# Causal differential attention in passes of 256 query columns, with scores computed two steps ahead

## The diff under test

A prompt head is walked twice, once for each half of the block's 512 query columns. A pass has 2 accumulators per map, in two banks, so that three pairs of banks are left for scores instead of two. The score matmuls run two steps ahead of the exp instead of one. Own keys that lie wholly before a pass are a full step ("full"). The head's closing work is done per pass, on half the columns. The sample streams keep their steps and also run two steps ahead.

```diff
-            OACC = PS[:, 2048:4096].rearrange("p (m t c) -> p m t c", m=2, t=4, c=256)
-            slots = {0: blk.pop("hist0") if "hist0" in blk else hist_load(0)}
-            fin_i = 0
+            OACC = PS[:, 3072:4096].rearrange("p (m t c) -> p m t c", m=2, t=2, c=256)
+            obk = [bBK[6], bBK[7]]
+            slots = {0: blk.pop("hist0") if "hist0" in blk else hist_load_inst(L, *insts[0])}
+            state = {"fin": 0, "yb": False, "sti": 0}
...
+            LA = 2
+
+            def run_pass(h, g, sl, qts_pass, c_base, kts, last_of_head):
...
-                def qk(kt, sbk):
+                def qk(kt):
+                    sbk = (state["sti"] % 3) * 2
+                    state["sti"] += 1
                     STB = PS[:, sbk * 512:sbk * 512 + 1024].rearrange("p (m c) -> p m c", m=2)
                     for m in range(2):
-                        op("pe", "matmul", out=STB[kt["kp0"]:kt["kp0"] + kt["nk"], m, kt["c0"]:kt["c1"]], lhsT=kt["K"](m), rhs=QT[m * 64:(m + 1) * 64, h, kt["c0"]:kt["c1"]], start=True, stop=True,
+                        op("pe", "matmul", out=STB[kt["kp0"]:kt["kp0"] + kt["nk"], m, kt["c0"] - c_base:kt["c1"] - c_base],
+                           lhsT=kt["K"](m), rhs=QT[m * 64:(m + 1) * 64, h, kt["c0"]:kt["c1"]], start=True, stop=True,
                            reads=kt["rb"] + [bQT[h]], writes=[bBK[sbk + m]])
-                    return STB
+                    return sbk, STB
...
-                        if (j + 1) * 128 < N:
-                            pieces.append((0, 128, (j + 1) * 128, N))
+                        if (j + 1) * 128 < kt["c1"]:
+                            pieces.append((0, 128, (j + 1) * 128, kt["c1"]))
                         pieces.append((0, 64, j * 128, (j + 1) * 128))
                         pieces.append((64, 128, j * 128 + 64, (j + 1) * 128))
...
                     for pi_, (a0, a1, c0, c1) in enumerate(pieces):
-                        op("act", "activation", out=Pt[a0:a1, :, c0:c1], in_=STB[a0:a1, :, c0:c1], func=AF.Exp, scale=0.125,
+                        op("act", "activation", out=Pt[a0:a1, :, c0:c1], in_=STB[a0:a1, :, c0 - c_base:c1 - c_base], func=AF.Exp, scale=0.125,
...
-                            bankid = 4 + m * 2 + qt // 2
-                            key = (bankid, qp0)
+                            bankid = 6 + m
...
                             if g["causal"]:
-                                o_ap = OACC[0:128, m, qt, 0:129]
+                                o_ap = OACC[0:128, m, qt - qts_pass[0], 0:129]
                                 l_ap = Pt[kt["kp0"]:kt["kp0"] + kt["nk"], m, qt * 128:(qt + 1) * 128]
...
-                sbks = [0, 2]
-                cur = qk(kts[0], sbks[0])
+                q = []
+                for i in range(min(LA, len(kts))):
+                    q.append(qk(kts[i]))
                 for i, kt in enumerate(kts):
-                    nxt = None
-                    if i + 1 < len(kts):
-                        nxt = qk(kts[i + 1], sbks[(i + 1) % 2])
-                    Pt, pb = ex(kt, sbks[i % 2], cur)
+                    if i + LA < len(kts):
+                        q.append(qk(kts[i + LA]))
+                    sbk, STB = q.pop(0)
+                    Pt, pb = ex(kt, sbk, STB)
                     pv(kt, Pt, pb, i == len(kts) - 1)
-                    cur = nxt
                     if pending and (i == 2 or i == len(kts) - 1):
                         pending.pop(0)()
...
+                fi = state["fin"] % 2
+                state["fin"] += 1
+                nq_ = len(qts_pass)
+                qt0 = qts_pass[0]
+                if var == 0:
+                    op("dve", "tensor_copy", out=OS[fi][:, :, 0:nq_, :], in_=OACC[:, :, 0:nq_, 0:129], reads=obk, writes=[bOS[fi]])
...
+                def fin_rest(h=h, fi=fi, nq_=nq_, qt0=qt0):
+                    op("dve", "reciprocal", out=RL[:, :, 0:nq_], in_=OS[fi][:, :, 0:nq_, 128], reads=[bOS[fi]], writes=[bRL])
+                    op("dve", "tensor_tensor", out=OS[fi][:, :, 0:nq_, 0:128], in0=OS[fi][:, :, 0:nq_, 0:128],
+                       in1=RL[:, :, 0:nq_].unsqueeze(3).to_broadcast([128, 2, nq_, 128]), op=ALU.mult, reads=[bRL], writes=[bOS[fi]])
+                    op("dve", "scalar_tensor_tensor", out=OA1[:, 0:nq_, :], in0=OS[fi][:, 1, 0:nq_, 0:128], scalar=NLAM[:, L:L + 1],
...
+                    for qi in range(nq_):
+                        op("act", "activation", out=OS[fi][:, 1, qi, 0:128], in_=OA1[:, qi, :], func=AF.Square, accum_out=SSO[:, h, qt0 + qi:qt0 + qi + 1],
...
+                    rsqrt(SSO[:, h, qt0:qt0 + nq_], RSO[:, h, qt0:qt0 + nq_], None, 1.0 / 128, EPS, [bSSOh[h]], [bSSOh[h]])
+                    for qi in range(nq_):
+                        qt = qt0 + qi
+                        first = not state["yb"]
+                        state["yb"] = True
+                        op("dve", "scalar_tensor_tensor", out=YB[:, qt, h * 128:(h + 1) * 128], in0=OA1[:, qi, :], scalar=RSO[:, h, qt:qt + 1],
+                           in1=GZ[:, qt, h * 128:(h + 1) * 128], op0=ALU.mult, op1=ALU.mult,
...
+                if g["causal"]:
+                    for qh in range(nt // 2):
+                        c_lo, c_hi = qh * 256, qh * 256 + 256
+                        qts_pass = [2 * qh, 2 * qh + 1]
+                        kts = []
+                        for i in range(nh):
+                            kts.append(dict(kind="hist", K=lambda m, i=i: KH[sl][m * 64:(m + 1) * 64, i * 128:(i + 1) * 128],
+                                            V=VH[sl][:, i, :], kp0=0, nk=128, c0=c_lo, c1=c_hi, rb=[bKH[sl]], rvb=[bVH[sl]], qts=qts_pass))
+                        for j in range(2 * qh + 2):
+                            if (j + 1) * 128 <= c_lo:
+                                kts.append(dict(kind="full", K=lambda m, j=j: KT[m * 64:(m + 1) * 64, h, j * 128:(j + 1) * 128],
+                                                V=VA[:, h, j, :], kp0=0, nk=128, c0=c_lo, c1=c_hi, rb=[bKT], rvb=[bVA[j]], qts=qts_pass))
+                            else:
+                                kts.append(dict(kind="diag", j=j, K=lambda m, j=j: KT[m * 64:(m + 1) * 64, h, j * 128:(j + 1) * 128],
+                                                V=VA[:, h, j, :], kp0=0, nk=128, c0=j * 128, c1=c_hi, rb=[bKT], rvb=[bVA[j]],
+                                                qts=[qt for qt in qts_pass if qt >= j]))
+                        run_pass(h, g, sl, qts_pass, c_lo, kts, True)
+                else:
+                    kts = []
+                    qc0, nq = g["qc0"], g["nq"]
+                    for i in range(nh):
+                        kts.append(dict(kind="hist", K=lambda m, i=i: KH[sl][m * 64:(m + 1) * 64, i * 128:(i + 1) * 128],
+                                        V=VH[sl][:, i, :], kp0=0, nk=128, c0=qc0, c1=qc0 + nq, rb=[bKH[sl]], rvb=[bVH[sl]], qts=[0]))
+                    k0, nk = g["cur"]
+                    kts.append(dict(kind="cur", K=lambda m, k0=k0, nk=nk: KT[m * 64:(m + 1) * 64, h, k0:k0 + nk],
+                                    V=VA[k0:k0 + nk, h, 0, :], kp0=k0, nk=nk, c0=qc0, c1=qc0 + nq, rb=[bKT], rvb=[bVA[0]], qts=[0]))
+                    run_pass(h, g, sl, [0], 0, kts, g is blk["groups"][-1])
```

More of the change, by code:

```diff
@@ L487, in attention @@
             nt = blk["nt"]
-            N = nt * 128
             var = blk["var"]
@@ L493, in attention @@
                     insts.append((h, g))
[L495 to L508, removed]
@@ L510, in attention @@
-            OACC = PS[:, 2048:4096].rearrange("p (m t c) -> p m t c", m=2, t=4, c=256)
-            slots = {0: blk.pop("hist0") if "hist0" in blk else hist_load(0)}
-            fin_i = 0
-            pending = []
[L514 to L534, removed]
@@ L541, in qk @@
                            reads=kt["rb"] + [bQT[h]], writes=[bBK[sbk + m]])
-                    return STB
+                    return sbk, STB
                 def ex(kt, sbk, STB):
-                    r0, r1 = kt["kp0"], kt["kp0"] + kt["nk"]
                     if kt["kind"] == "diag":
@@ L557, in ex @@
                         Pt, pb = PT[pi], bPT[pi]
-                        pieces = [(r0, r1, kt["c0"], kt["c1"])]
+                        pieces = [(kt["kp0"], kt["kp0"] + kt["nk"], kt["c0"], kt["c1"])]
                     for pi_, (a0, a1, c0, c1) in enumerate(pieces):
-                        op("act", "activation", out=Pt[a0:a1, :, c0:c1], in_=STB[a0:a1, :, c0:c1], func=AF.Exp, scale=0.125,
+                        op("act", "activation", out=Pt[a0:a1, :, c0:c1], in_=STB[a0:a1, :, c0 - c_base:c1 - c_base], func=AF.Exp, scale=0.125,
                            reads=[bBK[sbk], bBK[sbk + 1]], writes=[pb] if pi_ == 0 else [], adds=[] if pi_ == 0 else [pb])
@@ L566, in pv @@
                         for m in range(2):
-                            bankid = 4 + m * 2 + qt // 2
-                            key = (bankid, qp0)
+                            bankid = 6 + m
```

(28 more changed lines are left out.)

## The computation

```python
def diff_attn_core(q, k, v, lam, mask):
    scale = HEAD_DIM ** -0.5                    # HEAD_DIM = 64
    s = jnp.einsum('bqhjd,bkhjd->bhjqk', q, k).astype(jnp.float32) * scale   # j: 2 maps
    if mask is not None:
        s = jnp.where(mask[None, None, None], s, jnp.float32(-1e30))
    p = jax.nn.softmax(s, axis=-1)
    a = p[:, :, 0] - lam * p[:, :, 1]
    return jnp.einsum('bhqk,bkhe->bqhe', a.astype(v.dtype), v)
# prompt: mask = (kpos // 64) <= (qpos // 64); sample: no mask
# behind it, in each layer
    o = rmsnorm(o, attn_norm_g) * (1.0 - lam_init)
    y_b = jax.nn.silu(b_z) * o.reshape(B, L, D_B)
    merged = jax.nn.sigmoid(g_a) * (y_a @ w_pa) + jax.nn.sigmoid(g_b) * (y_b @ w_pb)
    x = x + merged @ w_out
```

## The kernel as it stood

| | |
|---|---|
| measured time, median of 2 runs | 8203.15 us (8168.97 to 8237.32) |
| the profiled execution: time, span of its slowest core | 7770.75 us, 7769.2 us |
| spans of the 8 cores | 7719.2 to 7769.2 us |
| mean granted TensorE clock, share of full speed | 0.858 to 0.864 |
| TensorE matmul busy | 5711.6 us (74%) |
| ScalarE busy | 3638.7 us (47%) |
| VectorE busy | 2491.4 us (32%) |
| chain that ended last, by engine | PE 46%, ACT 21%, DMA 11%, DVE 11%, issue 9% |

### Profiler output for the unedited kernel

The page is one execution under the profiler, slowest core; times in us unless marked ns, Lnnn a source line. Parts: engine busy times, 40 slices in busy tenths (PEclk is TensorE's granted clock), DMA queues, the critical chain, the costliest instruction groups (busy, mean ns, idle before and its releaser), DMA issues.

```text
span 7769.2 us, 118587 instructions; the slowest of 8 cores (7719.2 to 7769.2 us)
## 1 busy us (share of the span) xinstructions
PE 5711.6 (74%) x39897; PEld 2968.8 (38%) x40192; DVE 2491.4 (32%) x6281; ACT 3638.7 (47%) x6430; POOL 574.5 (7%) x502
## 2 busy tenths in 40 slices
PE   1756487767867787687868778687787687887667
PEld 0323243334433444343433434334344244444333
DVE  2252434433433343424233242231321411412222
ACT  0232243426252727265452845528548268276333
POOL 0101001100100010100001010010000100100000
PEclk9868688888998899798988999889899799999665
DMA  5969433352425141532425123251241430411552
GB/s 93 216 124 211 111 125 105 103 161 70 159 63 181 51 156 54 141 110 79 136 68 176 57 83 125 69 176 54 72 146 39 133 122 35 150 68 39 193 185 88
DMA packets 318307, 879.70 MB, mean 113 GB/s; under 512 B 87826, under 2 KB 188306, under 8 KB 262420
## 3 DMA queue, kind: packets, MB, share of 16 engines
q1 hardware_dynamic: 192532, 788.20, 29.8%
q0 software_dynamic: 125184, 83.90, 8.6%
HBM read 754.86 MB, written 201.05 MB: 123 GB/s over the span
## 4 chain that ended last, share of the span: by engine, by line
PE 46%; ACT 21%; DMA 11%; DVE 11%; issue 9%; POOL 1%; DVEq 1%; SPq 0%; ACTq 0%; POOLq 0%
PE PS L121 46%; ACT PT L121 11%; ACT PD L121 5%; DVE RQF L121 2%; DVE TA L121 2%; DVE OS L121 2%; DMA nvp<-STG 2%; ACT OS L121 2%; DMA W<-w_in 2%; DMA TBF<-ck 2%; DMA W<-WS 1%; DMA VC<-VH 1%; DVE HT L121 1%; ACT TA L121 1%; DVE UT L121 1%
## 5 line engine op out<-in xcount | busy, mean ns | idle before, releaser
L121 ACT ACTIVATE PT<-PS 128x1024 bf16<-128x1024 f32 (+2 forms) x2336 | 1907.5, 847 | 624.5 <-PE PS L121 615.0
L121 PE MATMUL PS<-VH,PT 128*128 128x129 bf16 x15360 | 1401.8, 236 | 566.8 <-ACT PT L121 421.5
L121 PEld LDWEIGHTS PS<-VH,PT 128*128 128x128 bf16 x15360 | 985.4, 103 | 1142.2 <-issue 1127.7
L121 PE MATMUL PS<-HT,W 128*128 128x512 bf16 (+1 forms) x5648 | 1249.0, 380 | 221.2 <-DVE TA L121 95.9
L121 PE MATMUL PS<-W,HT 128*128 128x512 bf16 x4123 | 984.4, 394 | 101.7 <-DMA W<-w_in 42.6
L121 PEld LDWEIGHTS PS<-HT,W 128*128 128x128 bf16 x5760 | 556.4, 102 | 910.6 <-issue 381.8
L121 PE MATMUL PS<-UT,KH 64*128 64x512 bf16 (+1 forms) x4608 | 856.1, 376 | 4.3 <-ACT SG L121 4.2
L121 DVE COPY OS<-PS 128x1032 f32<-128x1032 f32 (+1 forms) x160 | 171.2, 1070 | 2138.3 <-PE PS L121 2137.8
L121 PEld LDWEIGHTS PS<-W,HT 128*128 128x128 bf16 x4224 | 419.4, 100 | 639.3 <-issue 198.3
L121 ACT ACTIVATE PD<-PS 64x256 bf16<-64x256 f32 (+4 forms) x1408 | 516.4, 396 | 97.3 <-PE PS L121 74.2
L121 ACT ACTIVATE STG<-PS 128x1024 f32<-128x1024 f32 x132 | 134.7, 1023 | 856.4 <-PE PS L121 682.9
(11 more groups left out here) (92 smaller groups left out, 4306.1 us busy)
## 6 DMA issues: line engine op xcount, KB each, us to landing
W<-WS SPq DMA_DIRECT2D x384, 1024.0 KB, 6.3
WS<-W SPq DMA_DIRECT2D x48, 1024.0 KB, 9.6
W<-w_in POOLq DMA_DIRECT2D x36, 1024.0 KB, 26.6
nkp<-STG SPq DMA_DIRECT2D x64, 512.0 KB, 3.1
nvp<-STG SPq DMA_DIRECT2D x64, 512.0 KB, 7.7
VC<-VH SPq DMA_DIRECT2D x32, 516.0 KB, 9.8
VH<-VC SPq DMA_DIRECT2D x32, 516.0 KB, 4.8
VH<-cv POOLq DMA_DIRECT2D x32, 512.0 KB, 9.3
```

Of the source, the lines that this page charges most:

```text
L121: ins = getattr(eng, fn[0])(**fn[1])
```

## Expected

ScalarE was taken to set the pace in the history steps. Terms of -134 (history), +112 (second ends), +48 (first block) and -90 us (samples) gave about -60 us of 8,203: 8,150 us predicted, range 7,960 to 8,400 us.

## Timing with the edit

New time over old: 1.0705, so slower.

The kernel became slower. The median of 11 executions is 8530.57 us (8299.12 to 8702.72), against 8156.67 us (7775.73 to 8246.1, 10 executions) before; even its fastest execution is longer than the longest of the kernel before. In most executions of either kernel the cores of one die, or of both, show a lower granted clock than in the fastest ones, so the ratio of the times, 1.0705 with a 95% interval of 1.059 to 1.082, is formed of the others alone (7775.73 and 7783.93 us before; 8299.12, 8315.87 and 8370.13 us after). The profiled execution took 8352.57 us, against 7770.75 us.

A forecast was written before the change was run, and what follows sets the result against it.

The forecast's parts named there:

- ScalarE sets the pace: History steps: with scores two steps ahead the wait goes, a half step costs about 0.535 us; gain 134 us over 1,792 steps.
- a lower clock might hide part of gain and loss: Whole kernel: the profiled execution ran 5% shorter than timed ones, so a lower TensorE clock may hide part; no size given.
- the sum: Whole kernel: history, second ends, first block and sample streams, -134 + 112 + 48 - 90 = about -60 us of 8,203.
- The ends of the heads: Prompt heads with history: two ends each instead of one, estimated +1 us for each of 112 heads, +112 us.
- The first block: First block's 16 heads: VectorE's small operations are doubled, +3 us per head, +48 us.
- The samples: Sample streams, 512 steps with 172.3 us of idle: looking two ahead should remove about half, -90 us.
- The other side: History: every 512-element exp costs its full 595 ns, 80 us slower, about 8,400 us; slower by over 2% had chance 0.25.

## Review

### Why the prediction was wrong

**The outcome and its cause.** The change made the kernel 7% slower because its 256-column steps cut TensorE's work into narrow pieces (2 score matmuls, then 4 accumulating ones), with which TensorE sets the pace and the granted clock stays at 1.2 GHz for long in the attention. In the last prompt block the attention's clock fell from 0.96 to 0.78 and its time rose from 307.2 to 354.6 us. Taking two key tiles per step, with the two passes, the two ends and the lookahead kept, gave a clock of 0.99 and 260.2 us there, and a fastest kernel time of 7502.55 us in place of 8299.12 (on another chip, where the kernel before took 7780.45). With the exp cut back to 512 elements it was 1.00 and 272.7 us, so the narrow exps are not the cause. With the scores only one step ahead the changed kernel took 9162.59 us, so neither is the deeper lookahead. Cutting only the history steps of the kernel before in two, with its one end per head and its old order, gave 0.55, 456.4 us and 8959.47 us. A smaller part of the loss, in the first two blocks, is the doubled closing work.

**How the profile shows it.** TensorE changes twice per step between scores and accumulation. At 1.2 GHz a half step of the changed kernel takes 0.87 us, and the weight loads stand still for 0.22 and 0.20 us of it at the two changes. ScalarE, with 0.60 us of exp, waits. In the late blocks of core 4, half-clock stretches began about a head's end before the change and were over after 3 to 14 us; after it many last 10 to 70 us. With two key tiles per step the last prompt block has a single one, of 3.4 us. The Trainium skill, page "TensorE: Matmul & The Clock Gate", section "A second HAM failure mode: psum-queue depth-cycling", says of another kernel, which cycles through PSUM banks, that TensorE "micro-idles between MM groups frequently enough that HAM oscillates" between half and full clock (MM groups are runs of matmuls, HAM is the clock gate). This case agrees: the clock changes between 0.50 and 1.00 all through the attention, with gaps of 0.20 to 0.22 us between groups at half clock. It adds that with groups twice as wide the low clock nearly goes (0.99 in place of 0.78).

**The step that failed: "ScalarE sets the pace", with the clock taken as given.** The prediction priced a half step with ScalarE as its limit (0.535 us) and took this for all 1,792 history steps, a gain of 134 us; that a lower clock might hide part of gain and loss was one sentence without a number. TensorE's own time per half step, with its two changes of work, was not priced at all. It is what sets the pace: 0.87 us at 1.2 GHz, 1.74 us for both halves, in place of the 1.07 us of the sum. At 2.4 GHz it is 0.55 us, and that this lies near 0.535 us is luck: queued exps of 512 elements follow each other every 0.49 us when TensorE's pieces are wide. And the clock was no given: with the way TensorE's work was cut it went from 0.96 to 0.78, 0.99 and 0.55 in the last prompt block. All seven blocks with history together got 549 us slower on core 4, where the sum had -134 + 112 = -22 us.

**How much of it is clock.** As an estimate for the last prompt block, layer 2: a half step with its share of pass ends took 0.91 us in a stretch at 1.2 GHz and 0.69 us in one at 2.4. The block has 448 half steps and 16 full ones; all 464 at 2.4 GHz would take about 319 us of the 354.6, where the kernel before needed 307.2. So about three quarters of this block's loss is the low clock, and the rest narrow steps and pass ends at full clock. That was not isolated by a run, as nothing here sets the clock by itself.

**The ends of the heads.** The sum allowed 1 us per head with history for the second end. In the late blocks the ends can't have been more than a small part of the loss: with both ends kept and two key tiles per step the last block takes 260.2 us, 47 us less than before. In the second block, which has only 4 history tiles per head, the term was far too small. It had +16 us for both layers, and measured were 91.4 to 125.3 and 90.5 to 125.1 us, +69 us. With two key tiles per step the block still took 124.0 and 123.8 us, so neither the narrow pieces nor their clock made this loss. VectorE is busy for 76.9 us there instead of 49.5: the closing work sets the pace, as in the first block.

**The first block was undersized.** The sum had +48 us for it. Measured on core 4: 75.6 to 120.7 us and 75.1 to 120.3 us in the two layers, +90 us. The mechanism, the doubled small operations of VectorE, was right, and its size was not. There are no history steps, so the closing work sets the pace. This is the changed kernel's timeline there:

```profile
386.70 0.70 DVE L121 COPY OS<-PS 128x516 f32<-128x516 f32 x1 [13.79 <-PE PS L121]
...
394.81 0.69 DVE L121 COPY OS<-PS 128x516 f32<-128x516 f32 x1
...
395.65 0.81 PE L121 MATMUL PS<-VA,PD 128*128 128x129 bf16 x6 [4.13 <-DVE OS L121]
```

The copy of the next pass stands in VectorE's queue behind the small operations of the closing work, which start every 0.27 us though each lasts 0.16 to 0.17. These two copies so come 8.1 us apart, and TensorE waits 4.13 us for its accumulators. One of them (TENSOR_SCALAR on the tile RQF) lasts 169 ns on the average with 2 elements per partition and lasted 175 ns with 4 before the change, so half the columns save almost nothing, and there are twice as many. With two key tiles per step this block still took 114.7 us, so this loss is apart from the clock.

**The samples were oversized.** The sum had -90 us. The two layers gave 168.3 to 142.6 us and 168.8 to 143.5 us, -51 us. The mechanism held: with one step ahead in the changed kernel the same stretch took 168.5 us again. But the samples run at 1.2 GHz (0.51 to 0.53), and there too TensorE's two changes of work set a floor: its steps come 0.49 us apart, and the exps still wait 0.22 us each.

```profile
7851.78 0.10 PEld L121 LDWEIGHTS PS<-UT,KH 64*128 64x128 bf16 x2 [0.20 <-issue]
...
7852.20 0.28 ACT L121 ACTIVATE PT<-PS 128x128 bf16<-128x128 f32 x1 [0.22 <-PE PS L121]
7852.27 0.10 PEld L121 LDWEIGHTS PS<-UT,KH 64*128 64x128 bf16 x2 [0.20 <-issue]
```

**The other side, as it was named,** was that every narrow exp costs its full 595 ns (8,400 us). It does not: seven of them ran in 3.90 us at 2.4 GHz. The loss came another way, and the median of 8530.57 us went past the range's end of 8,400 us.

**Left open.** Outside the attention core 4 became 126 us shorter (core 0: 54 us). No run was made for that, and the cause stays open.

### What to carry to other kernels

Ask of every regrouping what it does to the piece of work TensorE gets between two changes, not only what it does to ScalarE's count of instructions: count TensorE's changes of work (here four for a key tile in place of two), price the step for TensorE as well as for ScalarE and at both clocks, and treat the share of low clock as an outcome of the change. If a pass has to be narrow, take two key tiles per step, so that one exp and one run of matmuls stay wide; with the deeper lookahead that turned a 7% loss into a gain of 3.6% (7502.55 against 7780.45 us, the fastest executions on one chip, one execution each). Closing work of many small operations should be split only where something long enough hides it: here the attention of the first two blocks, in which nothing did, lost 159 us.

### What the runs showed of the hardware that was not expected

The low clock can last while TensorE is nearly always shown as busy: in the 71 us at 0.50 of the changed kernel the matmul groups are busy for 69.47 us, by the table by stretch of core 4:

```profile
7437.00:7508.00 71.00, 69.47 (x482) 36.10 (x482) 13.49 (x60) 49.51 (x96) 0.00 (x0) 0.50 0.08 27
```

At 2.4 GHz the share is smaller (38.27 of 44 us in the stretch behind it). The busy column, in which the ends of matmuls are modelled, so says little of what the clock will do.

There is a third level. In the profiled execution with two key tiles per step, core 0 shows 0.81 for the attention of the last prompt block in layer 2. Core 2, of the same die, shows 0.99 over the same stretch of its own span:

```profile
6829.50:7098.50 269.00, 248.49 (x2937) 159.30 (x2937) 79.52 (x330) 252.42 (x373) 0.00 (x0) 0.81 0.13 47
6829.50:7098.50 269.00, 236.22 (x2969) 150.83 (x2967) 79.43 (x330) 246.44 (x374) 1.97 (x1) 0.99 0.17 61
```

In this block that costs little, 269.0 us against 260.2 us on core 4, where ScalarE is busy for most of the time (252.42 of 269.0 us on core 0). The Trainium skill, page "TensorE: Matmul & The Clock Gate", Part 1, tells of a peak-current limit of 13/16 of the clock for a whole die under dense matmuls on three or more cores; 0.81 is that share. That the whole die has it at once is not what this record shows, as core 2 has 0.99 there.
